# Sampled tokens' value tiles of the first half in full fp32 from raw weights, in two column strips

## The edit

The sampled tokens' tiles of I and V in half 0 (eight outputs, four in a layer) become the first tile of their unit. They are computed from `h_own`, an unrounded copy of the 64 tokens' normed rows that ScalarE makes once a layer, and from the raw weights, as plain fp32 matmuls of 128 columns; the unit's two weight blocks alternate between output partitions 0 to 63 and 64 to 127. Two copies evict the two strips. The load that reuses a raw slot of such a unit waits also for that output (`own_use`). Places of the steps in the list of outputs stay as they were.

```diff
--- before.py
+++ after.py
@@ -39,7 +39,8 @@
 WIDE = (320, 256)
 FIRST = (0, 320)
 PRO = (64, 0)
-TILES = (((64, P), (192, P), (0, TS)), ((0, P), (P, P)))
+TILES = (((0, TS), (TS, P), (TS + P, P)), ((0, P), (P, P)))
+TILE_AT = ((2, 0, 1), (0, 1))
 
 Out = namedtuple("Out", "n l ph i kind h k tile loads last ev evn")
 KINDS = ("F", "Q", "G", "I", "V", "QA", "K")
@@ -317,6 +318,11 @@
     return o.kind == "U" and o.tile in JOINT
 
 
+def own_tile(o):
+
+    return o.kind in ("I", "V") and o.h == 0 and o.tile == 0
+
+
 def unsplit(o):
 
     return mixed_u(o) and o.h == 1 and o.k < HC
@@ -433,6 +439,7 @@
     tmp = place("tmp", [P, 4, WIDE[0]])
     cst = place("cst", [P, 394])
     ones = place("ones", [P, P])
+    h_own = place("h_own", [P, KC, TS])
     masks = place("masks", [P, 3 * GROUPS - 2, P // 2], U8)
     ts_cache = place("ts_cache", [P, PAST])
     ts_new = place("ts_new", [P, HP * (TS + 2 * TB)])
@@ -545,7 +552,7 @@
              "b_in00", "b_in01", "b_in10", "b_in11", "kc_in0", "kc_in1", "vc_in00", "vc_in01", "vc_in10", "vc_in11",
              "ss_done", "ss_max", "sp_exp", "sp_norm", "sp_t", "spt_there", "spv_done", "mo_set", "sel_done", "so_there",
              "a_sq", "a_den", "a_ms", "a_root", "a_inv", "a_spr", "a_scaled", "a_hi", "a_lo",
-             "sq", "ssq", "n_ms", "n_root", "n_inv", "nap", "x_two", "h_hi", "h_even", "h_odd",
+             "sq", "ssq", "n_ms", "n_root", "n_inv", "nap", "x_two", "h_hi", "h_own", "h_even", "h_odd",
              "u_sq", "u_set", "j_sum", "j_hi", "j_lo", "j_done", "j_ev", "t_raw", "t_hi", "t_lo", "x_hi", "x_lo", "f_mul", "w_lo_0", "w_lo_1", "dv", "st_out", "k_out", "v_out", "y_out", "gained", "last_d", "w_hi_0"]
     S = {n: ctx.enter_context(nc.semaphore(n)) for n in names}
 
@@ -560,6 +567,8 @@
     for n, v in enumerate(single[RING:]):
         lo_of[v] = ("w_lo_d", n + 1)
     by = {(o.l, o.ph, o.i): o for o in outs}
+    own_use = {v: o.n for o in outs if own_tile(o) for v in o.loads}
+    own_last = {o.l: o.n for o in outs if own_tile(o)}
     last_pair = {(o.l, o.k): o for o in outs if o.kind == "J" and o.tile == Q_ORDER[0][-1]}
     u_no, sq_no, split_u = {}, {}, []
     for o in outs:
@@ -632,6 +641,8 @@
                     sp.wait_ge(S["j_lo"], PRODUCTS * (pair_of[v - RING] + 1))
                 else:
                     sp.wait_ge(S[lo_of[v - RING][0]], lo_of[v - RING][1])
+                    if v - RING in own_use:
+                        sp.wait_ge(S["blk"], own_use[v - RING] + 1)
                     if v in pair_of and pair_of[v] % HC:
                         sp.wait_ge(S["j_lo"], PRODUCTS * (pair_of[v] - 1) + E_S4 + 1)
 
@@ -931,6 +942,10 @@
                     else:
                         act.wait_ge(S["nap"], scaled_before(m) + c + 1)
                         A.activation(hh[h][:, c, :], (acc[h] if m else first_x)[:, c, :], ACT.Copy).then_inc(S["h_hi"], 1)
+                if (k, h, p) == (0, 0, 3):
+                    if l:
+                        act.wait_ge(S["blk"], own_last[l - 1] + 1)
+                    A.activation(h_own[:], (acc[0] if m else first_x)[:, :, 0:TS], ACT.Copy).then_inc(S["h_own"], 1)
 
             uses = [(S["ev_a"], outs[0].evn), (S["ev_a"], outs[1].evn)]
             gates = [0]
@@ -965,7 +980,13 @@
                         act.wait_ge(S["v_out"], 48 * o.l)
                     rows = TILES[o.h][o.tile][1]
                     dst = (vt if o.kind == "I" else va)[o.h]
-                    A.activation(dst[0:rows, o.tile, 256 * o.k:256 * o.k + 256], ps[0:rows, bank_of(o), 0:256],
+                    if own_tile(o):
+                        for b in range(2):
+                            c0 = 256 * o.k + P * b
+                            ins = A.activation(dst[0:TS, 2, c0:c0 + P], ps[TS * b:TS * b + TS, bank_of(o), 0:P], ACT.Copy)
+                        ins.then_inc(S["ev_a"], 1)
+                        return
+                    A.activation(dst[0:rows, TILE_AT[o.h][o.tile], 256 * o.k:256 * o.k + 256], ps[0:rows, bank_of(o), 0:256],
                                  ACT.Copy).then_inc(S["ev_a"], 1)
                 elif o.kind == "QA":
                     A.activation(qa[o.h][:, o.k, :], src, ACT.Copy).then_inc(S["ev_a"], 1)
@@ -1235,7 +1256,24 @@
                     if k in held:
                         pe.wait_ge(*held[k])
 
+            def own_rows(o):
+
+                bank, slot = bank_of(o), o.loads[0] % RING
+                for v in o.loads:
+                    pe.wait_ge(S[f"w_in{v % RING}"], 16 * (v // RING + 1))
+                pe.wait_ge(S["h_own"], o.l + 1)
+                take(bank)
+                for c in range(KC):
+                    for b in range(2):
+                        last = pe.matmul(ps[TS * b:TS * b + TS, bank, 0:P], h_own[:, c, :], raw[:, slot + b, c, :],
+                                         start=(c == 0), stop=(c == KC - 1))
+                last.then_inc(S["blk"], 1)
+                held[bank] = (S["ev_" + o.ev], o.evn)
+
             def gemm(o):
+                if own_tile(o):
+                    own_rows(o)
+                    return
                 h, n, bank = o.h, WIDE[o.h], bank_of(o)
                 for v in o.loads:
                     name, value = lo_of[v]
```

## The program it belongs to

```
h = rms_norm(x, g_mix_pre)                         # (tokens, 1024)
proj = einsum('btd,dc->btc', h, w_in)              # 3584 columns
q_r, f_r, i_r, g_r, q_a, k_a, v_a = split(proj)    # 512 columns each
rec_out, s_new = hgrn2_mixer(q_r, f_r, i_r, g_r, lb, g_rec_out, s0)
attn = attn_fn(q_a, k_a, v_a)                      # dilated windows, relative bias
x = x + rms_norm(concat(rec_out, norm(attn)) @ w_out, g_mix_post)
x = x + rms_norm(square(relu(rms_norm(x) @ w_up)) @ w_down, g_mlp_post)
```

## Baseline

| what | value |
|---|---|
| time, median of 3 | 1544.28 us |
| the profiled execution's own time | 1545.02 us |
| its span | 1543.1 us |
| TensorE (PE) busy | 1508.1 us, 98% |
| VectorE (DVE) busy | 1133.2 us, 73% |
| ScalarE (ACT) busy | 828.8 us, 54% |
| share of PE in the chain that ended last | 83% |
| granted TensorE clock | 0.993 of full speed |
| line 1254 (the matmuls of I and V), three groups of 320 | 93.5, 90.1 and 90.1 us busy |

### One profiled run, no edit

One profiled execution on the slowest core, in us unless ns is written; L12 is line 12 of the kernel. 1 busy time (PEld: TensorE's weight loads), 2 busy tenths in 40 slices (PEclk: granted clock), 3 DMA queues, 4 the chain that ended last, 5 costly groups with the idle time before them and its releaser, 6 DMA issues.

```text
span 1543.1 us, 30601 instructions
## 1 busy us (share of the span) xinstructions
PE 1508.1 (98%) x12010; PEld 1429.1 (93%) x12010; DVE 1133.2 (73%) x2135; ACT 828.8 (54%) x1593; POOL 125.8 (8%) x159
## 2 busy tenths in 40 slices
PE   8999999999999999999999999999999999999997
PEld 7998778998999999999999987899889999999996
DVE  7893678765677696888789756878555868769765
ACT  7446655575454534445764565446655545354653
POOL 1230123000100000000003200330000000000000
PEclk9999999999999999999999999999999999999999
DMA  6645653453444123145544467445435421303562
GB/s 222 196 148 174 247 202 127 137 174 110 148 151 138 36 90 108 59 150 177 178 149 124 163 223 253 131 142 164 158 96 164 149 84 56 137 29 110 175 200 98
DMA packets 76331, 222.78 MB, mean 144 GB/s; under 512 B 7923, under 2 KB 25715, under 8 KB 76060
## 3 DMA queue, kind: packets, MB, share of 16 engines
q1 hardware_dynamic: 76188, 220.81, 44.2%
HBM read 208.97 MB, written 14.44 MB: 145 GB/s over the span
## 4 chain that ended last, share of the span: by engine, by line
PE 83%; DVE 10%; issue 3%; ACT 3%; DMA 1%; SPq 0%; DVEq 0%; ACTq 0%
PE ps L1257 54%; PE ps L1312 12%; PE ps L1254 6%; DVE w_rest L1639 2%; PE ps L1516 1%; PE ps L1531 1%; PE ps L1503 1%; DVE sc L1997 1%; PE ps L1359 1%; DMA kc<-kcT 1%; PE ps L1365 1%; ACT w_high L866 1%; DVE h_rest L1843 1%; DVE norm_every L1793 1%; DVE square_sum L1782 1%
## 5 line engine op out<-in xcount | busy, mean ns | idle before, releaser
L1257 PE MATMUL ps<-h_high,w_rest 128*128 128x320 f32 (+1 forms) x1888 | 569.7, 302 | 2.9 <-DVE w_rest L1639 1.2
L1257 PE MATMUL ps<-h_rest,w_high 128*128 128x320 f32 (+1 forms) x1888 | 560.2, 297 | 0.0
L1257 PE MATMUL ps<-h_high,w_high 128*128 128x320 f32 (+1 forms) x1888 | 560.0, 297 | 0.0
L1639 DVE TENSOR_TENSOR w_rest<-w_raw,w_high 128x1024 fp32r<-128x1024 f32 x300 | 374.3, 1257 | 35.0 <-ACT w_high L866 34.1
L866 ACT ACTIVATE w_high<-w_raw 128x1024 fp32r<-128x1024 f32 x303 | 316.1, 1051 | 118.1 <-PE ps L1257 68.6
L1257 PEld LDWEIGHTS ps<-h_high,w_rest 128*128 128x128 f32 x1888 | 359.9, 191 | 18.7 <-issue 10.0
L1257 PEld LDWEIGHTS ps<-h_rest,w_high 128*128 128x128 f32 x1888 | 360.1, 191 | 0.5
L1257 PEld LDWEIGHTS ps<-h_high,w_high 128*128 128x128 f32 x1888 | 360.0, 191 | 0.0
L1257 PE MATMUL ps<-u_high,w_rest 128*128 128x320 f32 (+1 forms) x512 | 153.5, 300 | 0.0
L1257 PE MATMUL ps<-u_high,w_high 128*128 128x320 f32 (+1 forms) x512 | 151.7, 296 | 0.0
L1257 PE MATMUL ps<-u_rest,w_high 128*128 128x320 f32 (+1 forms) x512 | 151.7, 296 | 0.0
(11 more groups left out here) (269 smaller groups left out, 2568.1 us busy)
## 6 DMA issues: line engine op xcount, KB each, us to landing
w_raw<-w SPq DMA_DIRECT2D x336, 512.0 KB, 3.7
kc<-kcT SPq DMA_DIRECT2D x16, 512.0 KB, 8.1
vc<-vc SPq DMA_DIRECT2D x16, 512.0 KB, 6.9
s_in<-s SPq DMA_DIRECT2D x8, 512.0 KB, 6.0
ss<-s_in SPq DMA_DIRECT2D x8, 512.0 KB, 6.0
bias<-rel_scratch SPq DMA_DIRECT2D x8, 512.0 KB, 5.0
rel_scratch<-rel_row SPq DMA_DIRECT2D x1, 2560.0 KB, 13.9
bias<-rel_scratch SPq DMA_DIRECT2D x8, 256.0 KB, 4.8
```

Source lines behind the costliest of these rows:

```text
L1257: last = pe.matmul(ps[:, bank, 0:n], wt[:, slot, c, :], xt[:, c, :], **flags)
L1639: V.tensor_tensor(wlo[:, v % RING], raw[:, v % RING], whi[:, v % RING].bitcast(F32), ALU.subtract).then_inc(S["w_lo_d"], 1)
```

## Expected

TensorE was taken to bound the kernel where the change acts. 1544.3 less 7.6 (shorter tiles) plus 0.5 (copies, evictions) plus 18 (idle behind the late bias) gave about 1555 us, range 1547 to 1561.

## Timing with the edit

The edit cost 1.2% of the run time.

The changed kernel takes 1564.34 us, the median of four runs, against 1544.44 us for the kernel before: a ratio of 1.0119, interval 1.0107 to 1.0132. The profiled execution has a span of 1562.3 us against 1543.1, so 19.2 us more.

What follows compares the result with a forecast made beforehand.

Steps and rivals of the forecast that it cites:

- the mechanism: In the in-order load queue, a slot load waiting for its unit's own tile holds state, bias and key loads behind it.
- The idle stretches: TensorE right behind the own tile, waiting for the late fifth-head-step bias: 8.7 to 9 us per layer, 18 us in all.
- about 2 us of VectorE and ScalarE: After the fifth head step's bias lands: two reductions, a scaling and two exponentials add about 2 us, an estimate.
- The 4.8 us: Time the bias load of the fifth head step was taken to need from issue to landing.
- the clock after the idle stretch: TensorE once it resumes after the late bias: the forecast had no term for a slower clock.
- the gain of 7.6 us: Eight sampled-token tiles in the first half of both layers, each 0.95 us shorter, together 7.6 us.
- the prediction's other branch: Load queue: bias early enough or queue not held there, so only the gain is left, about 1538 us; faster 0.09.
- 0.5 us for copies and evictions: Token copies and the second eviction of the sampled-token tiles cost about 0.5 us, an estimate.

## Afterwards

### Why the prediction had the mechanism right and the size wrong

**The main cause: a load that waits holds the whole queue.** The kernel got slower, 1564.3 against 1544.4 us, because SyncE issues every load in one order and the new condition on a weight slot made it stand still for two outputs, with the state, bias and key loads behind it. Two runs show it. With the same waits, but each waiting load issued at the place of the tile it waits for, the kernel took 1544.0 us. With the waits as in the change, but the tiles computed by the old three products, it took 1567.9 us. So the arithmetic is innocent. So is the order of the tiles: with the new order, the old arithmetic and each load at its tile's place the kernel took 1545.9 us, against 1545.1 us for the kernel before in that session. The wait's place costs about 20 us (19.5 us by the ratios of the two sessions; 22.1 us with the old tile, within one session). The transfers' volume isn't the cause either: all kernels move the same loads, and in the changed kernel the DMA engines were 0.01 busy in the 6.7 us before the queue came free. The Trainium skill, page "DMA: Bandwidth & Descriptors", section "Anatomy of one DMA — SWDGE (gpsimd) path", notes that DMA engines do not wait on semaphores: the wait happens on the issuing sequencer before dispatch. The section is written for another issuing engine; for SyncE this trace agrees, with the first load issued 0.06 us after the end of the tile it waited for.

**The idle stretches came nearly as forecast, in part by luck: errors of both signs met in them.** Predicted were 8.7 to 9 us in each layer, 18 us in all, from a bias that is issued 2.5 us after the tile and lands 4.8 us later, plus about 2 us of VectorE and ScalarE. Measured were 9.4 and 9.3 us. The bias was issued 1.9 us after the tile and took 6.2 us to land (136.6, 138.5 and 144.8 us); VectorE and ScalarE took 1.7 us. The 4.8 us were the median of all eight loads of that size, which was the wrong figure to take: with the same 2 MB of weights and states issued ahead of it, this very load took 7.1 us in the first layer of the kernel before, and 6.4 us in the second.

**Missing, the first step that failed: the clock after the idle stretch.** The prediction ended the cost where TensorE resumed, with nothing for a slower clock. From the late transposition to the end of the next tile the kernel after took 6.75 us in the first layer (146.46 to 153.21), the kernel before 4.05 us (139.30 to 143.35), and in the second layer 6.01 against 4.05 us: 4.7 us in all. After the 9.4 us of idleness the granted clock was 0.56 in the stretch of 146.5 to 153.3 us, and the 24 matmuls of one tile took 4.90 us, where a like tile takes 3.06 us at the full clock. With the queue freed, this stretch has a clock of 1.00. The Trainium skill, page "TensorE: Matmul & The Clock Gate", part "The HAM clock gate", calls the half clock the default state, which activity releases; the trace agrees, as the clock fell with the idleness and came back to 1.00 under work.

**Mis-sized, the second: the gain of 7.6 us, which was counted in full.** Each tile did get shorter, as forecast: 1.92 us in the chain for 2.87 to 2.89 us before. But the prediction put every tile's gain on the path.

- The four value tiles run among the levels of the recurrence, for which VectorE and ScalarE prepare TensorE's operands. There TensorE merely reaches its wait earlier: at the last level of each layer it waited 3.5 us for VectorE instead of 1.6 us, and 1.6 us more for the queries (`q_mov`), which ScalarE copies only after it has rounded two weight blocks. That is 3.5 of the 7.6 us. With the later loads and only the recurrence inputs in full fp32 the kernel took 1544.3 us, against 1544.0 us with the value tiles too, so the value tiles bring nothing that can be measured.
- The recurrence-input tiles lose too. With the queue freed, TensorE waits 2.8 us more for the probabilities: 0.6 us because ScalarE rounds two weight blocks before it takes the exponentials, and 2.2 us because the bias of the seventh head step comes too late for the earlier TensorE (in the first layer VectorE had it at 145.8 us, and at 145.9 us in the kernel before). In the kernel before VectorE already waited 4.6 and 5.2 us for that bias while TensorE worked; the wait was there, and cost nothing yet.

Of 7.6 us, 1.8 are left between the kernels with the later loads that differ only in the arithmetic (1545.9 and 1544.0 us), and that difference is hardly clear of the noise. So the prediction's other branch, 1538 us if the queue is not held, was wrong by the same step: with the queue freed the kernel took 1544.0 us.

**The sum again.** 19.3 us more of waiting for the probabilities, 4.7 us of slow clock, 3.5 us of waiting for the levels, less 7.6 us for the shorter tiles, is 19.9 us; the span grew by 19.2 us and the median by 19.9 us. The prediction's sum lacked the clock and the level waits, 8.2 us, had the waits for the bias 1.3 us short, and held 0.5 us for copies and evictions that no run isolates (the copies took 0.62 us of ScalarE in each layer): together its error of 9 us. That the terms meet the span within 1 us is partly luck. TensorE's remaining waits shrank by 2.6 us, and its busy time fell by 1.0 us where 4.7 less 7.6 us would make it 2.9; both stay unexplained. The split between the terms is read from the traces; only the queue's part and the tiles' part were isolated by runs.

### What to carry to other kernels

In a queue that issues in order, a new condition on a transfer is a condition on everything behind it: list what is issued between that transfer's place and the moment the condition holds, and move the waiting transfer behind all of it. For how long a load takes to land, read that load at its place, and not the median of its kind (here 7.1 and 6.4 us against 4.8). An idle stretch of TensorE as long as this one (9.4 us) cost more than its length: add the slow clock after it, here 2.7 and 2.0 us. A shorter tile gains nothing where the next wait is for another engine's chain or for a load that comes no earlier; look also at the waits that other engines have under TensorE's work (4.6 and 5.2 us of VectorE here), since the shorter tile uncovers them.

### What the runs showed of the hardware

Full-fp32 matmuls that alternate between two column strips of 64 run at nearly twice the rate of those that stay in one strip. Two lines of the kernel before show it with the same shape:

```profile
53.05 0.88 PE L1365 MATMUL ps<-q_mov,reg 128*64 128x96 f32 x16
53.76 0.49 PE L1372 MATMUL ps<-q_mov,reg 128*64 128x96 f32 x4
```

Line 1365 alternates between output partitions 0 to 63 and 64 to 127, line 1372 writes one of the two alone. Less 0.25 us for one recorded matmul, that is 0.042 us each (0.63 us over 15) against 0.080 us (0.24 us over 3). The sampled tokens' tile alternates too: 32 recorded matmuls of 128 columns in 1.92 us, 0.06 us each, against 0.107 us for those of the same width that fill the array. So plain fp32 on 64 stationary columns was cheaper than three rounded products of 256 columns, 1.92 against 2.88 us.
